# Hybrid decoder step: the last expert group reordered, its fourth weight pair in two depth halves, separate buffers for fetched rows

**Profiler page.** One profiled execution on the slowest core, in us unless ns is written; L12 is line 12 of the kernel. 1 busy time (PEld: TensorE's weight loads), 2 busy tenths in 40 slices (PEclk: granted clock), 3 DMA queues, 4 the chain that ended last, 5 costly groups with the idle time before them and its releaser, 6 DMA issues.

```text
span 761.1 us, 10734 instructions
## 1 busy us (share of the span) xinstructions
PE 707.0 (93%) x4452; PEld 415.6 (55%) x4452; DVE 274.3 (36%) x733; ACT 164.4 (22%) x377; POOL 61.2 (8%) x91
## 2 busy tenths in 40 slices
PE   6999999999999999999999999999998977868984
PEld 3544557777656777777777775543333323323331
DVE  1250122585865651573254352251222101100335
ACT  3221222321455312321222102221101000100014
POOL 3010200010330000000010020030000000000110
PEclk9999999999999999999999999999999989999998
DMA  9983700870598520043144569577999999999981
GB/s 267 348 295 111 222 2 1 295 269 3 162 399 326 167 96 17 1 168 115 51 142 149 201 222 372 219 316 279 428 428 424 420 431 426 421 430 398 428 328 66
DMA packets 44346, 187.27 MB, mean 246 GB/s; under 512 B 5234, under 2 KB 5479, under 8 KB 36100
## 3 DMA queue, kind: packets, MB, share of 16 engines
q1 hardware_dynamic: 34944, 155.52, 52.4%
q0 software_dynamic: 9200, 30.80, 12.2%
q10 hardware_dynamic: 148, 0.20, 0.1%
HBM read 174.43 MB, written 16.83 MB: 251 GB/s over the span
## 4 chain that ended last, share of the span: by engine, by line
PE 77%; DMA 13%; DVE 5%; issue 3%; ACT 1%; POOL 1%; SPq 0%; DVEq 0%; POOLq 0%; ACTq 0%
PE PS L673 13%; PE PS L1021 13%; PE PS L1438 10%; DMA ring<-in_w_exp_down 8%; PE PS L1033 6%; PE PS L768 5%; PE PS L1494 5%; DMA arena<-in_cache_mem_k 2%; PE PS L795 2%; PE PS L684 2%; PE PS L659 2%; PE PS L1320 2%; DMA hT<-moe_out,sid 1%; PE PS L754 1%; PE PS L1470 1%
## 5 line engine op out<-in xcount | busy, mean ns | idle before, releaser
L1438 PE MATMUL PS<-ring,arena 128*64 128x512 f32 x416 | 96.7, 620 | 14.3 <-issue 14.3
L1021 PE MATMUL PS<-hT,ring 128*128 128x288 f32 x384 | 102.1, 414 | 0.0
L1804 ACT ACTIVATE arena<-PS 128x512 f32<-128x512 f32 (+7 forms) x128 | 51.1, 422 | 181.4 <-PE PS L673 50.2
L1021 PEld LDWEIGHTS PS<-hT,ring 128*128 128x128 f32 x384 | 70.1, 190 | 19.6 <-issue 1.5
L1438 PEld LDWEIGHTS PS<-ring,arena 128*64 128x64 f32 x416 | 34.1, 142 | 71.7 <-issue 71.6
L673 PE MATMUL PS<-ring,hT 128*128 128x512 f32 x160 | 70.3, 596 | 0.0
L1804 ACT ACTIVATE brT<-PS 128x256 f32<-128x256 f32 (+4 forms) x37 | 15.7, 424 | 197.0 <-PE PS L1438 150.2
L1033 PE MATMUL PS<-brT,ring 128*128 128x288 f32 x192 | 50.5, 412 | 0.3 <-DVE arena L2604 0.3
L768 PE MATMUL PS<-hT,ring 128*128 128x288 f32 x192 | 49.5, 411 | 1.3 <-DVE small L2370 1.3
L673 PEld LDWEIGHTS PS<-ring,hT 128*128 128x128 f32 x160 | 29.9, 190 | 37.3 <-issue 37.3
L3016 DVE SCALAR_TENSOR_TENSOR brT<-brT,PS 128x256 f32<-128x256 f32 x16 | 6.7, 420 | 107.7 <-ACT brT L1804 107.6
(11 more groups left out here) (396 smaller groups left out, 862.6 us busy)
## 6 DMA issues: line engine op xcount, KB each, us to landing
ring<-in_w_in SPq DMA_DIRECT2D x15, 2048.0 KB, 13.4
ring<-in_w_exp_gate SPq DMA_DIRECT2D x13, 2048.0 KB, 26.6
ring<-in_w_exp_up SPq DMA_DIRECT2D x13, 2048.0 KB, 31.2
ring<-in_w_exp_down SPq DMA_DIRECT2D x8, 2048.0 KB, 26.4
arena<-in_w_exp_down SPq DMA_DIRECT2D x4, 2048.0 KB, 32.0
arena<-in_w_exp_gate SPq DMA_DIRECT2D x3, 2048.0 KB, 17.3
arena<-in_w_exp_up SPq DMA_DIRECT2D x3, 2048.0 KB, 22.2
moe_in<-in_table SPq DMA_DIRECT2D x2, 2048.0 KB, 24.5
```

Of the source, the lines that this page charges most:

```text
L1021: ins = pe.matmul(PS[:, b, 0:T], w[:, 512 * k + 128 * (c % 4):512 * k + 128 * (c % 4) + 128], hT[:, k, :], start=(k == 0), stop=(k == KD - 1))
L1438: ins = pe.matmul(o[64 * hf:64 * hf + 64, :], hg[:, k, 64 * e:64 * e + 64], w[:, :, 512 * k + 256 * hf:512 * k + 256 * hf + 256], start=(k ...
L1804: return act.activation(o, i, f, **kw)
```

**Timings so far.**

- three runs: 763.8, 766.33, 766.83 us; median 766.33
- profiled execution, its span from the first to the last instruction: 761.1 us (its device time is not listed beside the three)
- PE busy: 707.0 us, 93% of the span
- DVE, ACT, POOL busy: 274.3, 164.4, 61.2 us
- mean granted TensorE clock: 0.982 of full
- transfers: 187.27 MB, 246 GB/s on average, 420 to 431 GB/s in most slices from 535 us on

**Task.**

```python
def hier_moe(h, ...):
    t = h.reshape(-1, D)
    lg = t @ w_router_group + b_router_group          # 4 groups, the best one is taken
    ...                                               # 4 experts in it, the two best are taken
    comb = p_grp * grp_1h * within                    # weight of every expert for every token
    for gidx in range(N_GROUPS):
        a = einsum('td,edf->tef', t, w_exp_gate[e0:e1])
        u = einsum('td,edf->tef', t, w_exp_up[e0:e1])
        act = silu(a) * u * comb[:, gidx, :, None]
        out = out + einsum('tef,efd->td', act, w_exp_down[e0:e1])

x = x + hier_moe(rmsnorm(x, norm_ffn), ...)
y = rmsnorm(x, final_norm)
```

**Patch.**

- `gate_up` of the last expert waits only for the first depth half of its weights (the first 4 of 8 chunks), makes 8 products, transposes the activation of expert 2 in between, waits for the rest and makes the other 8. SP sends that pair as four transfers of 1 MB.
- PE makes the second token product of experts 0 and 1 (`to_tokens(0, 1, p)`) behind the gate/up of expert 3 instead of ahead of it.
- BUSY falls from 3 to 1.
- Each tile's fetched rows have their own two buffers. Those of tiles 0 and 1 lie in the arena where the down weights of expert 0 stood, so POOL waits for the second half of the down products of experts 0 and 1, and then issues all four fetches one behind the other. DVE adds the rows of tile 0 ahead of expert 2's activation and those of tile 1 ahead of expert 3's, and the token sums of the moved product behind the latter.
- `scale_first` goes from DVE to POOL.
- ACT copies the transposed activation of expert 2 ahead of the sigmoid of expert 3.

```diff
+    back = [xg] + [[place(2 * D * j + D * k, 128, D)[0] for k in range(2)] for j in range(2)]
-    BUSY = 3
+    BUSY = 1
...
         def last_group(p):
             to_samples(0, p)
             gate_up(2, p, g)
+            gate_up(3, p, g)
             to_tokens(0, 1, p)
-            gate_up(3, p, g)
-            turn_act(2, p, g)
             turn_act(3, p, g)
...
         def gate_up(e, p, g):
+            halved = (e, g) == (EG - 1, G - 1)
+            if halved:
+                pe.wait_ge(sg("gu_half"), 32 * (p + 1))
+            else:
+                pe.wait_ge(*gready("g", e, p, g))
+                pe.wait_ge(*gready("u", e, p, g))
             pe.wait_ge(*gtaken("gu", e, p, g))
             for k in range(KD):
+                if halved and k == KD // 2:
+                    turn_act(2, p, g)
+                    pe.wait_ge(*gready("g", e, p, g))
+                    pe.wait_ge(*gready("u", e, p, g))
...
         def load_pair(q, p):
+                elif q == 6 * G - 2:
+                    sp.dma_start(gu_rows(dst, 0), w.rearrange("(p c) n -> p c n", p=128)[:, 0:KD // 2, :]) \
+                        .then_inc(sg("gu_half"), 16)
...
+            if q == 6 * G - 2:
+                for kd_ in ("g", "u"):
+                    w = a[{"g": "w_exp_gate", "u": "w_exp_up"}[kd_]][0, EG * g + e]
+                    sp.dma_start(gu_rows(gunit(kd_, e, g), 1), w.rearrange("(p c) n -> p c n", p=128)[:, KD // 2:, :]) \
+                        .then_inc(ring_full[gslot(kd_, e, g)], 16)
...
         def gather_rows(p):
             for i, t in enumerate(LAST_ORDER):
-                if i or not isinstance(p, int):
-                    pool.wait_ge(sg("rows_added"), 3 * p + i)
+                if i == 1:
+                    pool.wait_ge(*gfilled("dn", 1, p, G - 1))
+                elif i == 0 and not isinstance(p, int):
+                    pool.wait_ge(sg("rows_added"), 3 * p)
                 for k in range(2):
-                    pool.indirect_dma_start(xg[k][0:n, :], None, zrows,
+                    pool.indirect_dma_start(back[i][k][0:n, :], None, zrows,
...
+        def scale_first(p):
+            pool.wait_ge(sg("gfin_in"), 16)
+            pool.wait_ge(sg("rows_added"), 3 * p + 3)
+            for t in range(2):
+                pool.wait_ge(*lmoved(("y", 1, 0), t, p))
+                pool.tensor_tensor(scaled[t], x2[:, t, 0:512], gfin[:, 0:512], ALU.mult).then_inc(sg("scaled"), 1)
...
 # ACT
                 half_sigmoid(2)
+                act_out(2)
                 half_sigmoid(3)
-                act_out(2)
...
 # DVE
         def add_rows(i, p, step):
-            dve.wait_ge(sg("rows_in"), 96 * p + 32 * (i + 1))
+            dve.wait_ge(sg(f"rows_in{i}"), 32 * p + 32)
             if i:
-                dve.wait_ge(*lmoved(*tokens_use(0, 1, t), p))
+                dve.wait_ge(*lmoved(*tokens_use(0, 0, t), p))
...
                     add_samples(0, p)
+                    add_rows(1, p, step)
                 if (e, g) == (2, G - 1):
+                    add_rows(2, p, step)
+                if (e, g) == (3, G - 1):
                     add_tokens(0, 1, 0, p)
                     add_tokens(0, 1, 1, p)
-                    add_rows(1, p, step)
-                if (e, g) == (3, G - 1):
-                    add_rows(2, p, step)
...
                 add_samples(1, p)
-                scale_first(0, p)
                 add_tokens(1, 1, 0, p)
-                scale_first(1, p)
```

More of the change, by code:

```diff
@@ L1427, in gate_up @@
         def gate_up(e, p, g):
-            pe.wait_ge(*gready("g", e, p, g))
-            pe.wait_ge(*gready("u", e, p, g))
+            halved = (e, g) == (EG - 1, G - 1)
[4 more added lines that the diff above has]
+                pe.wait_ge(*gready("u", e, p, g))
             pe.wait_ge(*gtaken("gu", e, p, g))
@@ L1536, in last_reader, with gu_rows @@
             return gfilled("gu", e, p, g) if kind == "gu" else gfilled("dn", 2 * e + 1, p, g)
+        def gu_rows(dst, half):
+            return dst.rearrange("p (c n) -> p c n", c=KD)[:, KD // 2 * half:KD // 2 * (half + 1), :]
         def load_pair(q, p):
@@ L1554, in load_pair @@
                 sp.wait_ge(*last_reader(q - NPAIR, p))
-            elif not first and s_ == 2:
+            elif not first and s_ in (2, 6):
                 sp.wait_ge(sg("passed"), p)
@@ L1744, in gather_rows @@
                 n = TILES[t][1]
-                if i or not isinstance(p, int):
-                    pool.wait_ge(sg("rows_added"), 3 * p + i)
+                if i == 1:
+                    pool.wait_ge(*gfilled("dn", 1, p, G - 1))
+                elif i == 0 and not isinstance(p, int):
+                    pool.wait_ge(sg("rows_added"), 3 * p)
                 waited(p)
                 for k in range(2):
-                    pool.indirect_dma_start(xg[k][0:n, :], None, zrows,
+                    pool.indirect_dma_start(back[i][k][0:n, :], None, zrows,
                                             bass.IndirectOffsetOnAxis(sid[0:n, 2 * t + k:2 * t + k + 1], 0),
                                             bounds_check=(E - EG) * SLOTS - 1, oob_is_err=False) \
-                        .then_inc(sg("rows_in"), 16)
+                        .then_inc(sg(f"rows_in{i}"), 16)
+        def scale_first(p):
[4 more added lines that the diff above has]
+                pool.tensor_tensor(scaled[t], x2[:, t, 0:512], gfin[:, 0:512], ALU.mult).then_inc(sg("scaled"), 1)
         def read_slots(pr_, p, g):
@@ L1771, in slots_group @@
                 gather_rows(p)
+                scale_first(p)
                 return
@@ L2953, in add_rows @@
             n = TILES[t][1]
-            dve.wait_ge(sg("rows_in"), 96 * p + 32 * (i + 1))
+            dve.wait_ge(sg(f"rows_in{i}"), 32 * p + 32)
             xx = x2[0:n, t, :]
             if i:
-                dve.wait_ge(*lmoved(*tokens_use(0, 1, t), p))
+                dve.wait_ge(*lmoved(*tokens_use(0, 0, t), p))
             for k in range(2):
-                step(stt(xx, xg[k][0:n, :], w_low[0:n, 2 * t + k:2 * t + k + 1], xx, ALU.mult, ALU.add))
+                step(stt(xx, back[i][k][0:n, :], w_low[0:n, 2 * t + k:2 * t + k + 1], xx, ALU.mult, ALU.add))
             mark(sg("rows_added"), 1)
@@ L2979, in add_samples @@
             ins.then_inc(lfree("ys", pr_), 1)
-        def scale_first(t, p):
-            n = TILES[t][1]
-            dve.wait_ge(*lmoved(("y", 1, 0), t, p))
-            tt(scaled[t][0:n, :], x2[0:n, t, 0:512], gfin[0:n, 0:512], ALU.mult).then_inc(sg("scaled"), 1)
         def slots_out(pr_, p, g):
```

**Effect.** The edit hardly moved the run time (+0.47%).

The changed kernel takes 768.87 us (median of 20 runs, 765.16 to 770.59), the kernel before 765.63 on the same chips (20 runs, 761.19 to 767.42). The ratio is 1.0047, 95% interval 1.0032 to 1.0061: slower by 0.47%, 3.6 us (2.5 to 4.7). The forecast was 766.0, no change that can be told, with a chance of 0.12 for slower. The prediction took 3.8 us as the least that can be told; twenty runs a side told 3.6.

A forecast was written before the change was run, and what follows sets the result against it. TensorE and transfers were taken to take turns, weights (`in_w_exp_down`) above all. A 0.4 us loss at the last down products and 0.7 us tail gain gave -0.3 us on the 766.33 median: 766.0, range 762.5 to 769.5.

The forecast's parts named there:

- Part 2: Fetches on POOL: issues of 1.0 us from about 714.3; tile 0's rows at 727.05, tile 1's at 734.0.
- Part 3: Halves of expert 3: second half waits for fetched rows, starts 731.15; clock costs 0.85 us; gate/up ends 735.55.
- Part 4: Token products behind expert 3's gate/up: last down products from 738.6 to 745.7, before 745.3; loss 0.4 us.
- Part 1: Two of three keep-busy products go: down products start at 706.35, expert 2's gate/up 1.37 us earlier; no clock loss.
- rival (c): DVE's sample-tile sums block POOL's first fetch issue, tile 0's rows 2.5 us later: 768.5; chance 0.13 with (d).
- The sum: Whole forecast: +0.4 - 0.7 = -0.3 us, made against the profiled span and added to the median: 766.0.
- Part 5: Tail: final-gain products leave DVE, ACT's wait before the first logarithm goes, 0.73 us gained; POOL's multiplies hidden up to 2 us each.
- Rival (a): Tile 0's fetched rows come early, at 720.5, so expert 3's second half waits for weights: gain 3.0, 763.3; chance 0.20.
- (b): Both tiles' fetches share the queue evenly, rows at 734.0, expert 2's activation late: 772 to 774; chance 0.12.
- (d): Clock falls: full 1.7 us in expert 3's second half, last down products slowed 1.6: 768.5; chance 0.13 with (c).

The follow-up runs named there:

- experiment 5: Kernel before with one keep-busy product in place of three (BUSY = 1) alone: 765.47 us, ratio 0.9995.
- experiment 2: Changed kernel with DVE's sums of the sample tile's rows put ahead of the copies of the first down products: 766.69 us, ratio 1.0019.
- experiment 4: Kernel before with only `scale_first` moved to POOL: 765.14 us, ratio 0.9986.
- experiment 1: Changed kernel with DVE's order undone, rows of tiles 0 and 1 added behind the activations of experts 2 and 3: 764.21 us, ratio 0.9989.
- experiment 3: Changed kernel with six keep-busy products between expert 3's first half and the transposes of expert 2's activation: 767.84 us, ratio 1.0021.
- experiment 6: Changed kernel with DVE's order undone and expert 3's weight halves undone as well: 767.08 us, ratio 1.0012.
- 7: Changed kernel, DVE's order kept, with both tiles' fetches later, behind gate/up of expert 2: 777.93 us, ratio 1.0169.
- 8 to 11: Changed kernel, sample sums earlier, other tiles' rows behind expert 3's activation; fetches late 764.57 us, repeated 763.71, early 765.47, tile 0's later still 762.23.

**Why the prediction was wrong.**

Two steps failed: parts 2 and 3 made the fetch and the clock cheaper than they were, which brought the last down products 2.1 us too early, and part 4 compared them with a slowed block in the one trace of the kernel before, which was worth some 1.6 us on paper. The mechanism, a wait for fetched rows in place of one for weights, was forecast.

- **Part 1** was right in its times. From the group's start, down products and gate/up of expert 2 came at 22.63 and 32.26 us; forecast were 22.5 and 32.3. By itself the earlier start gains nothing that can be told (experiment 5).
- **Part 2**: the first issue was right (717.34 - 2.98 = 714.36, forecast 714.3), the one behind it late. "An issue takes 1.0 us" failed: the first took 2.01, rival (c). The Trainium skill, "SBUF — State Buffer", section "Who interferes with whom", has a VectorE instruction with two SBUF inputs contend with a GpSimd instruction that reads SBUF, over ports that are locked. The trace agrees for the first of the two sums only (717.19 to 718.45, the issue from 717.34 to 719.35): 1.0 us was lost, not the 2.5 that the rival took, and experiment 2 took it back. Tile 0's rows came at 731.47 - 2.98 = 728.49, forecast 727.05; tile 1's 1.75 us late (738.73 - 2.98 = 735.75, forecast 734.0). With the issue at 1.02 us, in experiment 2, the fetch took 12.89 us, where 12.75 was forecast, so nearly all of the 1.4 us is the issue's.
- **Part 3** had the mechanism: the wait for weights became a wait for fetched rows, and that is what bound. Two terms were mis-sized: the rows by 1.4 us, and the clock, taken as 0.85, at 5.21 - 3.65 = 1.56, near the upper end of the 0 to 1.7 stated. Gate/up of expert 3 ended at 740.99 - 2.98 = 738.0, forecast 735.55.
- **Part 4**: the last down products ran at 7.09 as forecast, but from 740.67 and not 738.6, to 747.8 and not 745.7; 2.1 us. **The other step that failed is its comparison**: "Before it was 736.60 + 8.69 = 745.3". I set the change's block at the full clock against one execution of before in which it was slowed, and so credited the change with 1.6 us. Experiments 4 and 5, with before's order there, both show 7.09. From the group's start to the end of this block the kernel before took 61.44 us, experiment 4 60.53 (its gate/up of expert 1 was slowed instead, to 9.97 us), experiment 5 59.45 and the changed kernel 63.91. So the credit was worth 0.9 to 2.0 us by these two traces. How often the block is slowed in the kernel before is not shown, since it has one trace.
- The sum also took that one execution for the median: "5.2 us lie around" its span. In every run with both listed the time is 1.8 to 2.2 us above the span, so the profiled execution took about 763 us (an estimate), 3 us less than the median to which the sum was added.
- **Part 5** was right in its term: the logarithm's wait went, 0.7 us, and POOL's multiply took 1.25 us, inside the bound of 2. But the tail gained another 1.0 us that no part names: from SP's last issue to the end of the program it is 4.3 us before and 3.3 now. DVE's last step before was at 755.85 and its end of the program at 760.8, behind SP's at 759.9; now they are at 760.61 and 762.6, ahead of SP's at 764.7. Every kernel made from the change shows the short end, experiments 4 and 5 the long one; why is open. The changed kernel's first logarithm, which no longer waits, then DVE's end before and now:

```profile
756.40 0.53 ACT L1836 ACTIVATE small<-small 32x1 f32<-32x1 f32 x2
```

```profile
L3085 DVEq DRAIN  x1: 40/40/40, 760.8 to 760.8; - x1
```

```profile
L3109 DVEq DRAIN  x1: 62/62/62, 762.6 to 762.6; - x1
```

- The miss: forecast -0.3; with +2.1 from lateness, +0.9 to +2.0 from the baseline and -1.0 at the end it would have been +1.7 to +2.8, against 3.6 (2.5 to 4.7) measured. Direction and most of the size come out; about 1 us is not accounted for by these single traces.
- Rival (a) needed rows at 720.5, and (b) rows after 731.5 on before's clock, for both tiles at once; they came at 728.5 and 7.3 us apart. So the 0.12 for slower was given to something that did not happen. What happened is (c) in a smaller dose and nearly the first half of (d), without its second. Both were forecast at 768.5, with 0.13 together; that the measured 768.87 lies beside them, and inside the range, is luck, since neither happened whole and the rest comes from the baseline.

**What to carry to other kernels.**

A half that starts earlier wins nothing while the activation between the halves queues on its engine behind something that is still on its way, as in the changed kernel. The order that was fastest here: put the sums of late rows last in program order, and the fetches where nothing waits for the bytes in front of them. When a forecast sets a block at one clock against the same block at another, ask whether that clock is the kernel's or the one execution's; one trace did not tell here.

**What was not expected of the hardware.**

- A fetch issue on POOL beside a DVE sum of two SBUF tiles took 2.01 or 2.02 us (the change and experiments 1, 3 and 6), and 1.02 without one beside it (experiments 2, 7 and 8 to 11).
- After 5.54, 4.29 and 13.22 us of PE idling the second half took 5.21, 5.35 and 6.41 us; after 1.42 and 2.19 us, and with products in the gap, 3.65. The length of the wait alone did not decide it: gate/up of the group's first expert took 7.09 us behind 3.74 us of idling in the kernel before (granted clock 1.00 from 684 to 688 us) and 8.78 behind 3.72 in the changed kernel (0.59 from 687 to 691), 7.09 behind 2.05 in experiment 4 and 8.78 behind 2.01 in experiment 1.
- SP's last two issues took 3.42 and 4.23 us, where the kernel before needs 0.91 for both, and so does experiment 6, which has all of the change but DVE's order and the halves. No weight waited behind them in SP's program:

```profile
705.80 7.70 SPq L1607 DMA_DIRECT2D ring<-in_w_exp_down  x2
```
